# Order of the projection units at the head of a superblock, in an attention layer on 8 cores

**Profiler page.** The page is one execution under the profiler, slowest core; times in us unless marked ns, Lnnn a source line. Parts: engine busy times, 40 slices in busy tenths (PEclk is TensorE's granted clock), DMA queues, the critical chain, the costliest instruction groups (busy, mean ns, idle before and its releaser), DMA issues.

```text
span 2131.6 us, 44448 instructions; the slowest of 8 cores (2102.8 to 2131.6 us)
## 1 busy us (share of the span) xinstructions
PE 1742.9 (82%) x14352; PEld 1074.6 (50%) x14352; DVE 1301.7 (61%) x2014; ACT 1182.3 (55%) x2190; POOL 503.1 (24%) x592
## 2 busy tenths in 40 slices
PE   3886787876887968988489897777777999999997
PEld 2663554644555636665266664444443445444443
DVE  4653575563564645655357566788875677776763
ACT  5553676763775756777467776888786111111110
POOL 1223123232133131331222312333322111111111
PEclk9998998997999989999799999999998999999999
DMA  8797867997669985799857997899866587777755
GB/s 215 205 223 192 178 166 188 155 194 171 148 146 169 182 202 168 159 184 199 166 153 168 190 184 175 153 179 180 169 159 173 162 221 233 209 209 201 195 172 179
DMA packets 135007, 387.67 MB, mean 182 GB/s; under 512 B 15600, under 2 KB 87808, under 8 KB 130912
## 3 DMA queue, kind: packets, MB, share of 16 engines
q10 hardware_dynamic: 5680, 178.06, 37.2%
q1 hardware_dynamic: 97024, 119.95, 20.7%
q0 software_dynamic: 32080, 86.82, 20.4%
HBM read 360.08 MB, written 230.06 MB: 277 GB/s over the span
## 4 chain that ended last, share of the span: by engine, by line
PE 54%; ACT 13%; issue 10%; DMA 8%; DVE 8%; another core or an unknown queue 3%; ACTq 2%; POOL 1%; DVEq 0%; SPq 0%; POOLq 0%
PE ps L1188 17%; PE ps L1300 10%; PE ps L1185 7%; PE ps L1319 5%; PE ps L1247 4%; PE ps L1332 4%; DMA scr_ab<-ra 3%; PE ps L1227 3%; ACT expt L1454 2%; PE ps L1199 2%; ACT nl L1439 2%; DVE pt L1633 2%; ACT nl L1435 2%; DMA xT<-scr_x 1%
## 5 line engine op out<-in xcount | busy, mean ns | idle before, releaser
L1188 PE MATMUL ps<-xT,rw 128*128 128x512 bf16 x2368 | 627.9, 399 | 91.8 <-DMA xT<-scr_x 80.5
L1633 DVE TENSOR_TENSOR pt<-expt,mask 128x512 bf16<-128x512 f32 x512 | 397.7, 793 | 176.1 <-ACT expt L1454 163.5
L1188 PEld LDWEIGHTS ps<-xT,rw 128*128 128x128 bf16 x2368 | 234.2, 104 | 333.5 <-issue 141.5
L1454 ACT ACTIVATE expt<-ps 128x512 f32<-128x512 f32 x512 | 297.1, 603 | 39.7 <-PE ps L1227 24.9
L1435 ACT ACTIVATE nl<-ps,epsS 128x512 f32<-128x512 f32 x257 | 176.2, 686 | 200.0 <-PE ps L1199 194.2
L1406 ACT ACTIVATE sq<-ps 128x512 bf16<-128x512 f32 x257 | 151.4, 589 | 173.4 <-PE ps L1188 172.4
L1185 PE MATMUL ps<-rw,xT 128*128 128x128 bf16 x3328 | 219.8, 223 | 15.2 <-issue 6.9
L1185 PEld LDWEIGHTS ps<-rw,xT 128*128 128x128 bf16 x3328 | 207.2, 119 | 25.1 <-issue 18.5
L1247 PE MATMUL ps<-pt,rd 128*128 128x128 bf16 (+1 forms) x1280 | 181.5, 272 | 46.6 <-DVE tt L1646 27.3
L1849 POOL COPY ra<-sq 64x512 bf16<-64x512 bf16 x64 | 65.7, 1026 | 618.0 <-DVE sq L1593 508.3
L1227 PE MATMUL ps<-ra,rd 128*128 128x128 bf16 (+1 forms) x1280 | 152.8, 236 | 29.4 <-ACT expt L1454 12.9
(11 more groups left out here) (174 smaller groups left out, 2585.0 us busy)
## 6 DMA issues: line engine op xcount, KB each, us to landing
xT<-scr_x SPq DMA_DIRECT2D x40, 1024.0 KB, 13.3
sa<-ca ACTq DMA_DIRECT2D x32, 1020.0 KB, 11.2
ra<-ca POOLq DMA_DIRECT2D x48, 512.0 KB, 7.2
rw<-win POOLq DMA_DIRECT2D x72, 256.0 KB, 17.1
rb<-x SPq DMA_DIRECT2D x32, 512.0 KB, 6.5
rb<-xh SPq DMA_DIRECT2D x16, 512.0 KB, 8.6
scr_x<-xT POOLq DMA_DIRECT2D x8, 1024.0 KB, 9.8
scr_ab<-ra SPq DMA_DIRECT2D x64, 128.0 KB, 6.6
```

What stands on the lines that cost most here:

```text
L1188: ins = pe.matmul(bank[:, 0:u.ncols], lhsT=wt[:, n, :], rhs=rhs, start=(n == 0), stop=(n == 7))
L1454: act.activation(out=EXPT[u.t % 3][:, :], in_=PS[3 + u.st][:, :], func=AF.Exp, scale=0.125).then_inc(s_exp, 1)
L1633: dve.tensor_tensor(out=PT[u.t % 4][:, :].rearrange("p (a c) -> p a c", c=256), in0=EXPT[u.t % 3][:, :].rearrange("p (a c) -> p a c", c=25 ...
```

**Timings so far.**

- median of 3 runs: 2132.72 us
- the profiled execution: 2133.18 us
- its span, slowest core (core 5): 2131.6 us
- spans of the 8 cores: 2102.8 to 2131.6 us
- TensorE (matmul) busy: 1742.9 us, 82%
- VectorE, ScalarE, GpSimd busy: 1301.7, 1182.3, 503.1 us
- mean granted TensorE clock of the cores: 0.937 to 0.944
- DMA: 387.67 MB, mean 182 GB/s
- TensorE's share of the chain that ended last: 54%

**Computes.**

```python
h = rms_norm(x, norm_gain)
parts = split(einsum("ntd,de->nte", h, w_in))          # D = 1024
a_qkv = [(rms_norm(q_g), rms_norm(k_g), v_g) for g in 1, 2, 3]   # windows 128, 512, 2048; dilation 1, 4, 16
for g in 1, 2, 3:                                       # 8 heads of 64
    o_g, lse_g = dilated_prompt(q_g, k_g, v_g, A_WINDOWS[g], A_DILATIONS[g])
o_b = banded_attention(bq, bk, bv, ..., sinks, 128, 1)  # mixer B, 8 heads on 2 kv heads
a = softmax_over_groups(lse) @ o_g * silu(z_a);  b = o_b * silu(z_b)
mixed = sigmoid(g_a) * (a @ w_branch_a) + sigmoid(g_b) * (b @ w_branch_b)
y = x + mixed @ w_out                                   # also new caches, and the samples' step
```

**Patch.** From the second job on, all seven units of window 0 and the first four of window 1 (keys and values of groups 1 and 2) are placed after the wide units of windows 0 to 2 and in front of the wide key and query unit of window 3. Before, only the first four units of window 0 stood there. The three left of window 0 and the four of window 1 stood behind the wide value units. The first job keeps its order. Further on, the loop over windows places only what is left of each list, and the tiles take their units by name (`uq1`, `uq2`, `uz`).

```diff
--- before.py
+++ after.py
@@ -684,7 +684,15 @@
                 return [block_parts(x_d, SBT * (s + 1), "x", next_fill[w], b, xfill[w], 4 * (s + 1) + w if b % 4 == 3 else None) for b in range(4 * w, 4 * w + 4)]
 
             w0 = window_units(0)
-            if c == 0 and last:
+            w1, n_w0, n_w1 = None, 4, 0
+            if c:
+                w1, n_w0, n_w1 = window_units(1), 7, 4
+                place([f(w) for w in range(3) for f in (k3_unit, q3_unit)])
+                place(w0[0])
+                place(w1[0][:n_w1])
+                assert not side
+                place([f(3) for f in (k3_unit, q3_unit)])
+            elif last:
                 place(w0[0][:4])
                 assert not side
                 place([f(w) for w in range(4) for f in (k3_unit, q3_unit)])
@@ -711,16 +719,17 @@
             for w in range(4):
                 gw = 4 * s + w
                 cu, pv_ = sl(gw + 1), sl(gw)
-                us, q1, q2, zi = w0 if w == 0 else window_units(w)
-                us = us[4:] if w == 0 else us
+                us, q1, q2, zi = w0 if w == 0 else w1 if w == 1 and c else window_units(w)
+                uq1, uq2, uz = us[4:]
+                us = us[n_w0:] if w == 0 else us[n_w1:] if w == 1 else us
                 fresh = c == 0 and s < NSB - 1
-                n_first = len(us) - 4 if w else 0
+                n_first = max(0, len(us) - 4) if w else 0
                 place(us[:n_first])
                 if fresh and w:
                     parts = next_blocks(w)
                     M += [p[0] for p in parts]
                 place(us[n_first:-1])
-                n_first = len(us) - 1
+                n_first = max(0, len(us) - 1)
                 assert not side
                 if fresh:
                     M += [parts[0][1], parts[1][1]]
@@ -732,11 +741,11 @@
                 if gw == NW - 2 and c < 3:
                     M += halo_far(c + 1, (s3 + 1) % 2)
                 after = len(M) + 1
-                fins = [Fin("A", h, c, gw, w, zi=zi, sz=us[-1]) for h in (0, 1)]
+                fins = [Fin("A", h, c, gw, w, zi=zi, sz=uz) for h in (0, 1)]
                 fins[1].other, fins[0].mate = fins[0], fins[1]
                 for h in (0, 1):
-                    band_tiles(after, c, h, K1S[cu], V1S[cu], K1S[pv_], V1S[pv_], [us[-3]], QR[q1][:, h, :], True)
-                    dil_tiles(after, c, h, 4, K2S[cu], 0, K2S[pv_], 0, V2S[cu], 0, V2S[pv_], 0, [us[-2]], QR[q2][:, h, :], 0,
+                    band_tiles(after, c, h, K1S[cu], V1S[cu], K1S[pv_], V1S[pv_], [uq1], QR[q1][:, h, :], True)
+                    dil_tiles(after, c, h, 4, K2S[cu], 0, K2S[pv_], 0, V2S[cu], 0, V2S[pv_], 0, [uq2], QR[q2][:, h, :], 0,
                               lambda r: (lambda ps: strided(ps, r, 4, 128)), False, fins[h])
                 qr_tile[q1] = qr_tile[q2] = fins[1].t_last = len(A) - 1
                 sz_fin[zi] = fins[1]
```

**Estimate beforehand.** TensorE was taken to bound the kernel where the change acts, except when loads of resident tokens come late. For the slowest core, -10.5 - 10 + 12 = -8.5 us gave 2124 us, range 2098 to 2146.

**Outcome.** New time over old: 1.0057, so slower.

The changed kernel takes 2145.62 us (median of 18 runs), the kernel before 2135.49 us (median of 18 runs beside them): ratio 1.0057, 95% interval 1.0034 to 1.0079. The slowest cores of the two profiled executions took 2143.2 and 2131.6 us; the mean of the eight cores went from 2118.5 to 2122.4 us only. One core's span moves by some 10 us either way from run to run, and the metric is the largest of eight.

The account below looks back on a forecast made before the run.

Parts of the forecast that it names:

- The one wait in a second superblock goes, seven units cover it.: Core 5, job 2, before window 3's wide key unit: the 10.51 us load wait goes, covered by some 20 us.
- The three larger waits at the heads of jobs stay, but for 3 to 4 us each.: Load waits where new jobs begin, 70 us together, stay; about 4 more tiles take off 10 us in all.
- Units without tiles lose 0.5 to 1 us each, 12 us in all.: At the front of six superblocks, 10 units without a tile instead of 6; each loses 0.5 to 1 us, 12 us.
- The strongest way to the other side: the dense stretch queues on VectorE's mask product, 0.4 us on each of 100 tiles.: Tiles in the dense stretch queue on VectorE's 0.8 us mask product, adding 0.4 us to some 100 tiles, giving 2160 us.

**Why the prediction was wrong.**

It forecast 2124 us, 8.5 us below the 2132.7 us before, and the kernel became slower by 0.57% (2145.6 us; 2135.5 before in the same comparison). The time lies inside the range of 2098 to 2146, at its edge; the direction was wrong.

**The main cause.** The change takes away waits for loads and gives as much and more back because it bunches the attention tiles. Tiles of group 3 and of window 0 can start only behind the wide value units. With eleven units of windows 0 and 1 in front of those, only 17 are left behind them to interleave with; windows 2 and 3 then carry 169 tiles instead of 120 in jobs 2 to 4, and take 363.0 us instead of 270.1. Of these 93 us, 49 are TensorE's own busy time, 1.0 us for each tile that came, and most of that is work that was only moved here from other stretches; 44 are new idle time, 39 of it in products with the values that wait for the mask product of their tile (4.5 us before, 43.6 after). Over the span mask waits rose from 15.0 to 51.7 us a core. It was shown by a run that left every unit where it was and only held those tiles back until four units of window 1 were done: mask waits 50.5 us, windows 2 and 3 at 363.8 us, and the time 2.0% above before.

Over jobs 2 to 4 as a whole TensorE's idle time fell by 13 us (152 to 139) and its busy time rose by 16 (667 to 683). So the mask waits ate most of what the loads gave, and the dearer busy time turned the rest into a loss. An estimate for some 5 of the 16 us is the time at the lower clock (last section); the row of matmuls is also broken more often, 134 times a core by more than 0.1 us instead of 94. Whether these breaks are the other 11 us is not shown.

**What the loads gave.** They were waited for 68.4 us a core before and 22.6 after, 46 us less. Some 10 us of this are chance: at the head of job 2, where the unchanged job 1 stands in front of the wait, it was 21.4 us before and 11.6 after, and in three more executions with the changed order of units 19.7 to 23.5. In those three kernels, each against its own twin in the old order, the load waits fell from 67.1 to 39.2 us (a fourth tile between score and product), from 69.6 to 36.3 (quarter copies on ScalarE) and from 64.3 to 38.9 (half mask products): 25 to 33 us.

**"The one wait in a second superblock goes, seven units cover it."** Right. The 10.5 us before the wide key unit of window 3 on core 5 are gone, and the seven units that now fill the place take about 16 us, not the 20 assumed.

**"The three larger waits at the heads of jobs stay, but for 3 to 4 us each."** Wrong in size. The stretch up to that unit fell from 29.5 to 13.6 us (job 3) and from 30.1 to 11.0 us (job 4), means of six cores. I counted the tiles added between the load's issue and its use at 1 us each, but the bunched windows in between are slower than that: windows 2 and 3 of the superblock before take 64 to 66 us instead of 45 to 47. That time is lost first and the wait saved with it. With the change in first superblocks only, the windows were quick, the waits came back (29.8 and 29.5 us), and the kernel was 0.5% slower than before. At the head of job 2, with the unchanged job 1 in front, four of eight cores still wait 17 to 23 us; there the step was right.

**"Units without tiles lose 0.5 to 1 us each, 12 us in all."** The step that failed: the cost of bunching was put at the wrong place, and at nothing where it stands. The front runs well: in second superblocks, from the first unit of window 0 to the wide value units, the seven moved units made 31.5 us out of 16.8, 2.1 us each, and TensorE is busy for 9 tenths of it. The 3.09 us a unit that the estimate came from are misread: between the two units that start at 784.44 and 787.53 us stand the scores and products of two tiles, which take what was called lost. TensorE's timeline before, core 5:

```profile
786.43 0.39 PE L1227 MATMUL ps<-ra,rd 128*128 128x128 bf16 x4
786.65 0.60 PE L1247 MATMUL ps<-pt,rd 128*128 128x128 bf16 x4
787.04 0.43 PE L1227 MATMUL ps<-ra,rd 128*128 128x128 bf16 x4
787.31 0.38 PE L1247 MATMUL ps<-pt,rd 128*128 128x256 bf16 x3
```

The cost of bunching sits at the other end, where the tiles go: 44 us of new idle time in windows 2 and 3 of jobs 2 to 4. That term was left out of the sum.

**"The strongest way to the other side: the dense stretch queues on VectorE's mask product, 0.4 us on each of 100 tiles."** The waits came where this says, 37 us more of them a core against 40 named, but the agreement of the two figures is luck. They are not 0.4 us on each of 100 tiles: core 5 has 58 such waits instead of 17, 0.9 us each. And the row of the wait names VectorE, but VectorE is no bottleneck there. With the mask product halved in jobs 2 to 4 the mask waits fell by 8 us only, and the time by 12 us, where the same cut in the old order brought 8. With ScalarE's copies of group 3 cut to a quarter, 5 us less work in a window where it is busy 90%, the window became 1.3 us shorter and the time stayed (1.0051). With four tiles instead of three between score and product the mask waits fell to 36 us, others grew by more, and the kernel stood 1.1% above before. What is left is the length of the chain through three queues that are worked off in order (score on TensorE, exponential on ScalarE, mask on VectorE, product on TensorE), with two or three tiles behind each unit and three tiles of distance. That is argued from what fell, not shown: no run made the chain shorter and got the time back, and which link would have to become shorter was not found.

**What stays open.** The ledger for jobs 2 to 4 closes at 3 us more than before (822.4 against 819.0 us, mean of six cores in one execution of each), or at 6.5 over all eight cores (827.2 against 820.7), the timed medians at 10 us more. The luck of that one execution at the head of job 2 is as large as the gap: with quarter copies in both orders the changed one takes 14 us more over jobs 2 to 4 (828.1 against 813.7, eight cores), with half mask products 12 us more (826.6 against 814.5). The waits saved differ by core, 30 us on the core that was slowest after and 60 on another, while the mask waits rose by 34 to 39 us on every core; how much of the metric, the largest of eight, comes from that was not tried.

**What to carry to other kernels.**

When units are moved to the front to cover a load, count what is left behind to interleave with the work that depends on them: here 49 tiles moved into windows that had none to spare, and what was won at the loads (46 us in the profiled execution, 25 to 33 in others) was paid in waits for the mask (37 us) and in busier stretches. A wait that goes away may have been paid for by a stretch that became slower just before it; put only the slower stretch into the old kernel, and the two can be told apart. The engine that a wait row names is the last link of a chain; halve that link before believing that it is the bottleneck. And a wait read from one execution can hold 10 us of chance: compare it in a second pair.

**What the runs showed of the hardware.**

The same load of 1 MB, issued at the same point of the program, took 53.1 us in one execution and 21.1 us in another. Issue of the load of window 2 for job 2, core 1, before:

```profile
L1944 SPq DMA_DIRECT2D xT<-scr_x x1: 524/524/524, 434.9 to 434.9; - x1
...
DMA to landing us min/median/max: 53.1/53.1/53.1
```

and after:

```profile
L1953 SPq DMA_DIRECT2D xT<-scr_x x1: 523/523/523, 438.1 to 438.1; - x1
...
DMA to landing us min/median/max: 21.1/21.1/21.1
```

Beside it run the cache copies issued by ScalarE's queue, weight loads issued by GpSimd's, and stores on the load's own queue. The Trainium skill, "DMA: Bandwidth & Descriptors", section "Issuing engines are not separate DMA queues", says that DMAs issued by different engines end up on the same 16 DMA engines and interleave. No run here shows the interleaving itself. What the traces show is that the landing time changes 2.5-fold although up to the use of that load the order of units and tiles is the same in both kernels and only weight tiles are loaded in another order; which neighbour makes the difference was not tried.

A mask product takes 0.69 us (the median in these windows), but two of them beside GpSimd's products took 2.83 us together. Timelines of VectorE and of GpSimd after, core 5:

```profile
981.42 2.83 DVE L1642 TENSOR_TENSOR pt<-expt,mask 128x512 bf16<-128x512 f32 x2 [2.02 <-ACT expt L1463]
```

```profile
980.88 1.15 POOL L1867 TENSOR_TENSOR ld<-ld,ra 128x512 f32<-128x512 f32 x1 [13.79 <-ACT ld L1480]
982.29 1.41 POOL L1873 TENSOR_TENSOR ra<-tt,ld 64x512 bf16<-64x512 f32 x1 [0.27 <-POOL ld L1867]
```

The Trainium skill, "SBUF — State Buffer", section "SBUF: two separate sides", says that a VectorE operation with two SBUF inputs and a GpSimd operation that reads SBUF take turns on a shared pair of ports, each holding it for the whole instruction. The rows agree: the pair of mask products ends at 984.25 us, 0.55 us behind the GpSimd product that ended at 983.70.

With the new short waits goes a lower clock. In window 3 of second superblocks TensorE was busy for 9.0 us at the lower of its two clock levels (1.2 GHz) in the changed kernel and for 2.8 us before (means of six cores). In the window 3 of core 5 shown above it fell to the lower level at 992.3 us, just behind the longest of the mask waits, and before that at 982.1 us, behind a wait of 2.01 us for ScalarE:

```profile
991.96 0.71 PE L1256 MATMUL ps<-pt,rd 128*128 128x128 bf16 x4 [2.52 <-DVE pt L1642]
993.28 1.01 PE L1256 MATMUL ps<-pt,rd 128*128 128x128 bf16 x4 [0.61 <-DVE pt L1642]
```

Over jobs 2 to 4 it is 66 against 57 us; as an estimate, work at half the clock takes twice as long, so that is worth 5 us. That the waits are what lowered the clock was not tried by itself.
